# Softmax probabilities of attention heads 4 to 7 scaled on VectorE instead of GpSimd

### What is the reference?

```python
def _latent_attention(q_lat, q_rope, ckv, k_rope, q_pos, k_pos):
    sc = (jnp.einsum('bqhr,bkr->bhqk', q_lat, ckv)
          + jnp.einsum('bqhe,bke->bhqk', q_rope, k_rope)).astype(jnp.float32) * SOFTMAX_SCALE
    sc = jnp.where(k_pos[None, None, None, :] <= q_pos[None, None, :, None], sc, NEG_BIG)
    p = jax.nn.softmax(sc, axis=-1).astype(ckv.dtype)
    return jnp.einsum('bhqk,bkr->bqhr', p, ckv)
...
    o = jnp.einsum('bshr,rhv->bshv', o_lat, lw['w_uv']).reshape(b, s, D_ATTN)
    return o * jax.nn.silu(z_attn)
```

### Which lines change?

VectorE takes the reciprocals as before. For heads 4 to 7 it then multiplies the block of probabilities by the reciprocal itself, and signals a semaphore of its own, on which TensorE's transposes wait; GpSimd has no multiplies for these heads. `link` makes the next VectorE instruction wait for the reciprocal's end.

```diff
@@ -298,6 +298,7 @@
+    v_n = sem("late_probs_normed")
@@ -1271,7 +1272,12 @@
         def inverse_sum(h, b):
             dve.wait_ge(a_p, 4 * h + b + 1)
             k = 4 * (h % 2) + b
-            dve.reciprocal(rsum[:, k:k + 1], rsum[:, k:k + 1]).then_inc(v_rs, 1)
+            if h < 4:
+                dve.reciprocal(rsum[:, k:k + 1], rsum[:, k:k + 1]).then_inc(v_rs, 1)
+                return
+            link(dve.reciprocal(rsum[:, k:k + 1], rsum[:, k:k + 1]))
+            x = pr[:, h % 2, poff(b):poff(b) + P * (b + 1)]
+            dve.tensor_scalar(x, x, rsum[:, k:k + 1], None, ALU.mult).then_inc(v_n, 1)
@@ -1494,7 +1500,7 @@
             for b in range(4):
-                if h < H:
+                if h < 4:
                     norm(h, b)
@@ -1844,7 +1850,10 @@
             for qb in range(kb, 4):
-                pe.wait_ge(g_n, 4 * h + qb + 1)
+                if h < 4:
+                    pe.wait_ge(g_n, 4 * h + qb + 1)
+                else:
+                    pe.wait_ge(v_n, 4 * h + qb - 15)
```

### What does the profiler show before the change?

One profiled execution on the slowest core, in us unless ns is written; L12 is line 12 of the kernel. 1 busy time (PEld: TensorE's weight loads), 2 busy tenths in 40 slices (PEclk: granted clock), 3 DMA queues, 4 the chain that ended last, 5 costly groups with the idle time before them and its releaser, 6 DMA issues.

```text
span 574.7 us, 12428 instructions
## 1 busy us (share of the span) xinstructions
PE 534.4 (93%) x4754; PEld 452.3 (79%) x4754; DVE 380.9 (66%) x706; ACT 288.3 (50%) x627; POOL 115.7 (20%) x126
## 2 busy tenths in 40 slices
PE   7999998999999999999999999898889769999992
PEld 5899997999888888888887665465555459999992
DVE  5674988753776656744542355379987689998674
ACT  7333221133554565554262554466687588775440
POOL 2110000000000000000000360448846531110260
PEclk8999999999999999999999899999999999999997
DMA  8342122275787888598875420542446427869622
GB/s 331 120 143 79 56 84 86 90 238 205 238 261 239 292 260 286 168 340 286 269 233 173 113 70 17 178 113 76 75 135 252 135 77 243 295 206 393 224 92 74
DMA packets 56556, 104.12 MB, mean 181 GB/s; under 512 B 7289, under 2 KB 26082, under 8 KB 56370
## 3 DMA queue, kind: packets, MB, share of 16 engines
q1 hardware_dynamic: 56498, 103.34, 55.7%
HBM read 95.68 MB, written 7.73 MB: 180 GB/s over the span
## 4 chain that ended last, share of the span: by engine, by line
PE 74%; DVE 14%; DMA 4%; ACT 4%; issue 3%; SPq 0%; POOL 0%; DVEq 0%; ACTq 0%
PE pm L1548 18%; PE pm L1549 15%; PE pm L1550 15%; PE px L1664 4%; PE px L1680 3%; PE pm L1788 2%; DMA ea<-ac_dram 2%; PE px L1841 2%; DMA dec<-ac_dram 2%; PE px L1839 2%; DVE w_lo L935 1%; PE px L1779 1%; DVE dec L1209 1%; DVE u L999 1%; PE pm L1828 1%
## 5 line engine op out<-in xcount | busy, mean ns | idle before, releaser
L1548 PE MATMUL pm<-xw_hi,w_lo 128*128 128x260 f32 x544 | 163.2, 300 | 3.3 <-DVE w_lo L1059 2.2
L1549 PE MATMUL pm<-xw_lo,w_hi 128*128 128x260 f32 x544 | 154.5, 284 | 0.0
L1550 PE MATMUL pm<-xw_hi,w_hi 128*128 128x260 f32 x544 | 154.3, 284 | 0.0
L1548 PEld LDWEIGHTS pm<-xw_hi,w_lo 128*128 128x128 f32 x544 | 103.1, 190 | 19.3 <-issue 11.9
L1549 PEld LDWEIGHTS pm<-xw_lo,w_hi 128*128 128x128 f32 x544 | 103.2, 190 | 0.2
L1550 PEld LDWEIGHTS pm<-xw_hi,w_hi 128*128 128x128 f32 x544 | 103.2, 190 | 0.0
L587 ACT ACTIVATE w_hi<-w_raw 128x1024 fp32r<-128x1024 f32 (+1 forms) x54 | 55.7, 1031 | 82.0 <-PE pm L1550 79.5
L935 DVE TENSOR_TENSOR w_lo<-w_raw,w_hi 128x1024 fp32r<-128x1024 f32 (+1 forms) x54 | 67.1, 1245 | 25.2 <-ACT w_hi L587 25.2
L1452 POOL TENSOR_TENSOR xdte<-xdt,toend 128x512 f32<-128x512 f32 x8 | 10.2, 1277 | 119.1 <-DVE xdt L1190 119.1
L1438 POOL COPY xlast<-xbc 128x11 f32<-128x11 f32 x12 | 2.3, 193 | 158.1 <-DVE xbc L957 158.1
L665 ACT ACTIVATE alpha<-nmh 128x1 f32<-128x1 f32 x32 | 9.4, 295 | 45.9 <-DVE nmh L1012 45.8
(11 more groups left out here) (296 smaller groups left out, 1304.2 us busy)
## 6 DMA issues: line engine op xcount, KB each, us to landing
page<-in_cache SPq DMA_DIRECT2D x128, 288.0 KB, 3.5
w_raw<-in_w_in SPq DMA_DIRECT2D x34, 512.0 KB, 5.0
w_raw<-in_w_out SPq DMA_DIRECT2D x16, 512.0 KB, 4.7
wo_raw<-in_w_out SPq DMA_DIRECT2D x15, 512.0 KB, 5.7
dec<-ac_dram SPq DMA_DIRECT2D x16, 256.0 KB, 10.0
hring<-in_ssm_state SPq DMA_DIRECT2D x8, 512.0 KB, 6.9
o_ssms<-hring SPq DMA_DIRECT2D x8, 512.0 KB, 6.8
w_raw<-in_w_qb SPq DMA_DIRECT2D x6, 384.0 KB, 2.9
```

Source lines behind the costliest of these rows:

```text
L1548: pe.matmul(out, wl, xh, start=start, stop=False)
L1549: pe.matmul(out, wh, xl, start=False, stop=False)
L1550: return pe.matmul(out, wh, xh, start=False, stop=stop)
```

### How fast was the old version?

| | |
|---|---|
| time, median of 3 runs | 577.53 us (573.34 to 578.93) |
| the profiled execution | 576.48 us, span 574.7 us, granted clock 0.988 |
| PE busy (TensorE matmul) | 534.4 us, 93% |
| DVE busy (VectorE) | 380.9 us, 66% |
| ACT busy (ScalarE) | 288.3 us, 50% |
| POOL busy (GpSimd) | 115.7 us, 20% |
| chain that ended last | PE 74%, DVE 14%, DMA 4%, ACT 4%, issue 3%, POOL 0% |

### What happened to the run time?

Change in run time: +0.9%.

| | before | after |
|---|---|---|
| time, median | 577.48 us (573.34 to 578.93, 4 runs) | 582.95 us (581.08 to 584.49, 4 runs) |
| ratio after/before, 95% interval | | 1.009 (1.0047 to 1.0133) |
| profiled execution | 576.48 us, span 574.7 us | 582.40 us, span 580.6 us |
| granted clock, mean | 0.988 | 0.983 |

What follows compares the result with a forecast made beforehand. No one engine was taken as the bound throughout: VectorE nearly full at head 4, then a chain between TensorE, ScalarE and VectorE. Terms 1.9 + 0.7 + 0.7 + 0.3 + 1.5 - 1.8 - 1.0 = +2.3 us; forecast 579.5 us, range 575.5 to 584.5.

Steps and rivals of the forecast that it cites:

- the sum, +2.3 us: Whole kernel: four head costs, slower updates and two reliefs added up to +2.3 us, or 0.4%.
- GpSimd's multiplies hardly held TensorE up: Later heads' chain: TensorE waits for GpSimd's multiplies once, for 0.2 us, so taking them from GpSimd gives almost nothing.
- Each multiply costs what a VectorE instruction of its width costs: VectorE, heads 4 to 7: 0.28 us for 128 columns to 0.68 for 512; 7.7 us for four heads, upper bound.
- Head 4, on a nearly full VectorE: Where head 4 is normalised, VectorE busy 43.03 of 45 us: its multiplies add their full price, +1.9 us.
- 1.0 us of relief elsewhere: Elsewhere in the kernel: multiplies taken from GpSimd free some VectorE time, about -1.0 us.
- Head 5, +0.7 us: Head 5: two narrow multiplies ahead of a state update and the last maximum add 0.7 us; others fall into idle time.
- The early scalings slow the updates by 1.5 us: GpSimd's last four scalings start near 451 instead of 457 and slow VectorE's updates at 453.10: about +1.5 us.
- head 6's widest multiply adds 0.7: Head 6: only the widest multiply, behind the reciprocal at 451.26, counts: +0.7 us.
- Head 7, +0.3 us: Head 7: its multiplies on VectorE add 0.3 us.
- The scalings leave the stretch behind: Stretch of mixlo_a and the weight split, behind the scalings' new place: without them beside it, about -1.8 us.
- The strongest way to the slow side: All 7.7 us land on the path, VectorE's idle gaps moving along: 585 us; slower by over 1% had chance 0.16.

### Why the prediction held in its range and was too low in its size

The change moved 16 multiplies of softmax probabilities from GpSimd to VectorE. It was forecast at 579.5 us (+2.0 us, range 575.5 to 584.5), with 0.80 for staying within 1%; measured were 582.95 us, +5.5 us, a ratio of 1.009 with an interval up to 1.0133. The range held it, but the sum, +2.3 us, got less than half of the loss. The largest misses lay on the same side (the clock 1.9 us, contention 1.1, the relief behind it 1.1), so it was the width of the range that held the result, and not the terms.

**The main cause** is not the multiplies. Without them in its queue, GpSimd ran its last four group scalings 5 us earlier, beside VectorE's `mixlo_s` and `hring`, on which the last exponentials of the attention hang. TensorE's wait there grew from 2.9 to 6.2 us, and then its clock fell. Of the 5.9 us between the two profiled spans, 4.6 came behind head 7's first scores: 130.0 us from there to the end instead of 125.4. With GpSimd made to wait in the places of head 7's multiplies, and all multiplies left on VectorE, that stretch took 125.4 us again and the kernel 577.48 us, 0.9989 of before (0.9945 to 1.0033). With nothing but these scalings moved forward in the kernel before, it took 581.05 us, 1.0046 of before (1.0003 to 1.0089). With the multiplies left out altogether it still took 580.96 us.

Point by point:

- *GpSimd's multiplies hardly held TensorE up, so moving them gains almost nothing.* Right: before the change TensorE waited 0.2 us for them.
- *Each multiply costs what a VectorE instruction of its width costs, up to 0.68 us, 1.9 us a head and 7.7 in all, as an upper bound.* It was no bound. With GpSimd idle they took 0.29, 0.36, 0.42 and 0.49 us, 1.56 us a head, but in heads 4 to 6 some ran beside GpSimd's work, and the heads took 2.73, 2.95, 2.73 and 1.55 us: 10.0 us in all. TensorE's steps ahead of head 7 grew by only 1.5 us all the same.
- *Head 4, on a nearly full VectorE, pays the whole price, +1.9 us, and there is 1.0 us of relief elsewhere.* Its step grew by 0.33 us in the profiled pair. The relief was here: its updates of the sample states took 1.14 us instead of 2.71, as neither multiplies nor a gate ran on GpSimd beside them.
- *Head 5, +0.7 us.* +0.98 in the profiled pair, and the same in every profile with the multiplies on VectorE. There the multiply of 128 columns took 1.32 us beside a gate of GpSimd, and the maximum of the next block stood behind it. It was not all the multiplies' time: with no multiplies on any engine the step had still grown by 0.52 us.
- *The early scalings slow the updates by 1.5 us, and head 6's widest multiply adds 0.7.* The mechanism was right and the contention mis-sized. From the reciprocal to the maximum VectorE took 7.78 us instead of 4.41: 0.77 for the multiply, 1.60 for `mixlo_s` up to the next instruction, 1.00 for `hring`. So contention cost 2.6 us where 1.5 had been counted: only `hring` was in the sum, not `mixlo_s`, which stands directly ahead of it in the queue. (The 0.77 us holds some contention too: that multiply took 0.73 us, and 0.49 with the scalings held back.) That the scalings would start near 451 us was foreseen; they started at 451.97.
- *Head 7, +0.3 us.* Nothing is to be seen of it: with the clock held up by 6 added matmuls the step from its last scores to the next value matmuls took 6.62 us, as before the change.
- *The scalings leave the stretch behind, which gains 1.8 us.* It gained 0.68 us. `mixlo_a` did take 0.69 us instead of 1.35, and the weight split behind it 1.22 instead of 2.30, but ScalarE and TensorE were waited for there as well.
- *The strongest way to the slow side: all the multiplies' time lands on the path, 585 us.* It didn't. With the scalings held back, all 16 multiplies on VectorE left the kernel at 577.48 us.
- *What the sum left out: the clock.* This is the step that failed outright. The wait was treated as a plain addition. Behind the wait of 2.9 us the granted clock had stayed at 1.00, the 2.4 GHz level. With 6.2 us it was 0.52 over the following 5 us, nearly all at the 1.2 GHz level, and the two pairs of score matmuls took 2.05 and 2.02 us instead of 1.10 and 1.07. With 6 matmuls added in TensorE's idle time they took 1.10 and 1.07 us again and what follows started 1.9 us sooner, at an unchanged start of the scores.

The Trainium skill, "TensorE: Matmul & The Clock Gate", Part 1 (the HAM clock gate), describes these two levels and that idling drops the array to the lower one; the trace agrees, 1.00 before and 0.52 behind the long wait. The Trainium skill, "SBUF — State Buffer", section "Who interferes with whom", says that a VectorE instruction with two SBUF inputs contends with a GpSimd instruction that reads SBUF, and one with a single input outside the two-port modes doesn't; the trace agrees, as `mixlo_s` and `hring` were slowed and a maximum of 384 columns read from PSUM took 0.54 us beside the scalings and 0.55 with GpSimd idle.

The rest of the loss lies ahead of head 7's first scores, and it is for the most part the change's, not scatter. The kernel before and the kernel with only its scalings moved run the same program up to there. They reached that point 1.66 us apart (449.27 and 447.61), but 1.08 us of that was there at head 4's first scores, and from the first scores of head 5 to those of head 7 they took 22.96 and 22.97 us. The profiled kernels with the multiplies on VectorE took 24.10 or 24.11 us. Head 4's step took 15.27 and 14.68 us in those two and 15.58 to 15.66 with the multiplies moved. Together that is 1.5 to 2.1 us, which the times with the scalings held back don't show; their interval, up to 1.9 us, leaves room for most of it.

What stays open: what of this is the multiplies' own time and what is contention, as it wasn't tried to hold back GpSimd's other work in heads 4 to 6. And when the clock falls: in another profiled execution of the changed kernel it fell in other places too, once to 0.66 over 5 us behind a wait of 2.02 us, where the first had kept 1.00 behind one of 2.38. That execution took 586.31 us, so that such losses are also part of the scatter of the times.

### What carries over to other kernels?

Work taken from an idle-looking engine also took time there, and that time kept the next instruction of its queue in place. Before moving work, follow what both queues do next and what will then run side by side: the pacing wait, put back without the work, took 5.5 us off the changed kernel. And price a longer wait of TensorE with its clock: here 3.4 us of wait cost 5.3.

### What did the runs show of the hardware?

The multiply on VectorE was faster alone than the 0.28 to 0.68 us of the maximum by which it had been priced, from 256 columns up, and much slower beside GpSimd. These lines are the timeline of the changed kernel. The first two instructions ran beside each other, the third and fourth with GpSimd idle:

```profile
430.50 1.27 POOL L1477 TENSOR_TENSOR xbc<-xbc,z 128x512 f32<-128x512 f32 x1 [2.46 <-DVE xbc L1224]
430.53 1.32 DVE L1280 TENSOR_SCALAR pr<-pr,rsum 128x128 f32<-128x128 f32 x1
...
461.37 0.29 DVE L1280 TENSOR_SCALAR pr<-pr,rsum 128x128 f32<-128x128 f32 x1
...
467.02 0.49 DVE L1280 TENSOR_SCALAR pr<-pr,rsum 128x512 f32<-128x512 f32 x1
```

The slow multiply ended 0.08 us behind the end of the GpSimd instruction that had begun 0.03 us ahead of it, and that one lost nothing: 1.27 us, as the scalings take too. Alone, 384 more columns cost the multiply 0.20 us, where they cost the maximum 0.40 (0.28 to 0.68). The Trainium skill, "VectorE: DVE Perf Modes", section "Mode 2×_2P", says that an fp32 `tensor_scalar` within SBUF uses both read ports and gets twice the rate; 0.20 us against 0.40 agrees with it.

Where both queues were full, who lost differed. GpSimd's first four scalings in the changed kernel kept their 1.27 us each, and VectorE's four updates beside them took 4.17 us instead of the 1.13 that they take alone. The last four took 6.02 us, so that there both sides lost:

```profile
442.98 5.11 POOL L1495 TENSOR_TENSOR xbc<-xbc,r_pre 128x512 f32<-128x512 f32 x4
...
444.32 4.17 DVE L1234 SCALAR_TENSOR_TENSOR hring<-bcs,dxs,hring 128x128 f32<-128x128 f32 x4
```
